# Feed-forward stages: the down products of the last eight hidden blocks placed at the end, token half 0 first, with the next norm's work on half 0 beside half 1

## The diff under test

The hidden buffers hold eight blocks instead of four. Down products of blocks 0 to 13 stay where they were. The loop over blocks 14 to 21 has gate and up products only; the four down tiles of those blocks are loaded after all gate and up tiles, their pieces are split two after block 20, two in block 21 and four after it. TensorE then makes the down products of token half 0 for all eight blocks, and after them those of half 1, first column half 0, then 1. In the next stage's head the norm of half 0 is finished before the sums of half 1, for three of the stages that follow a feed-forward stage in full (hybrid, ffn(3), mla) and for the even layer including its second norm. ffn(2) and ffn(5), which follow other stages, keep the old order.

```diff
--- before.py
+++ after.py
@@ -575,8 +575,8 @@
-            def __init__(self, m):
-                self.m = m
+            def __init__(self, m, ahead=True):
+                self.m, self.ahead = m, ahead
...
@@ -633,6 +633,8 @@
             def early(self, dve):
                 self.columns(dve)
                 self.add_first(dve)
+                if self.ahead:
+                    self.settle(dve, 0)
                 self.add_half(dve, 0)
...
+
+            def settle(self, dve, a):
+
+                self.inverse(dve, a, S_INV, S_SPREAD, a + 1)
+                for h in range(2):
+                    self.centre(a, half_row(h)).then_inc(normed_dve.sem, normed_dve.up())
...
             def dve(self, dve, split_lo, hi, lo):
                 self.add_half(dve, 1)
-                for a in range(TT):
-                    self.inverse(dve, a, S_INV, S_SPREAD, a + 1)
-                    for h in range(2):
-                        self.centre(a, half_row(h)).then_inc(normed_dve.sem, normed_dve.up())
+                for a in range(1 if self.ahead else 0, TT):
+                    self.settle(dve, a)
                 split_lo(0)
                 for c in range(4):
...
@@ -793,33 +799,51 @@
+            def settle(self, dve, a, n):
+
+                x = x_tok[:, a, :]
+                self.inverse(dve, a, S_INV, S_SPREAD, n)
+                nc.vector.scalar_tensor_tensor(out=x, in0=x, scalar=col(S_MEAN, a), in1=self.rows.g,
+                                               op0=ALU.add, op1=ALU.mult).then_inc(vstep.sem, vstep.up())
+                dve.wait_ge(vstep.sem, vstep.count)
+                nc.vector.scalar_tensor_tensor(out=x, in0=x, scalar=col(S_INV, a), in1=self.rows.b,
+                                               op0=ALU.mult, op1=ALU.add).then_inc(x_ready.sem, x_ready.up())
+                dve.wait_ge(x_ready.sem, x_ready.count)
+
+            def scaled_half(self, a, h):
+
+                return nc.vector.tensor_scalar(self.n[:, a, half_row(h)], x_tok[:, a, half_row(h)], col(S_RINV, a), None,
+                                               ALU.mult).then_inc(normed_dve.sem, normed_dve.up())
+
             def early(self, dve):
                 LayerNorm.add_first(self, dve)
+                dve.wait_ge(loaded[self.rows.slot], self.rows.need)
+                self.settle(dve, 0, 1)
                 LayerNorm.add_half(self, dve, 0)
+                self.inverse(dve, 0, S_RINV, S_RMS, 2)
+                for h in range(2):
+                    self.scaled_half(0, h)
 
             def early_act(self, act):
                 LayerNorm.early_act(self, act)
+                self.mean_square(act, 0)
 
             def dve(self, dve, split_lo, hi, lo):
                 LayerNorm.add_half(self, dve, 1)
-                dve.wait_ge(loaded[self.rows.slot], self.rows.need)
-                for a in range(TT):
-                    x = x_tok[:, a, :]
-                    self.inverse(dve, a, S_INV, S_SPREAD, a + 1)
-                    nc.vector.scalar_tensor_tensor(out=x, in0=x, scalar=col(S_MEAN, a), in1=self.rows.g,
-                                                   op0=ALU.add, op1=ALU.mult).then_inc(vstep.sem, vstep.up())
-                    dve.wait_ge(vstep.sem, vstep.count)
-                    nc.vector.scalar_tensor_tensor(out=x, in0=x, scalar=col(S_INV, a), in1=self.rows.b,
-                                                   op0=ALU.mult, op1=ALU.add).then_inc(x_ready.sem, x_ready.up())
-                dve.wait_ge(x_ready.sem, x_ready.count)
+                self.settle(dve, 1, 3)
                 self.rows.free(x_ready)
-                self.scaled(dve, split_lo, hi, lo, 2)
+                dve.wait_ge(spread_ready.sem, spread_ready.base + 4)
+                nc.vector.reciprocal(col(S_RINV, 1), col(S_RMS, 1)).then_inc(shift_ready.sem, shift_ready.up())
+                dve.wait_ge(shift_ready.sem, shift_ready.count)
+                self.scaled_half(1, 1)
+                split_lo(0)
+                for c in range(4):
+                    self.low(dve, hi, lo, c)
...
             def act(self, act, split_hi, hi):
                 self.spread(act, 1)
                 split_hi(0)
-                for a in range(TT):
-                    self.mean_square(act, a)
+                self.mean_square(act, 1)
                 act.wait_ge(shift_ready.sem, shift_ready.base + 1)
                 self.scaled_act(act, hi)
...
-        HELD = 4
+        LATE = 8
...
-            hh, hl = (t[:, :].rearrange("p (a t) -> p a t", a=HELD) for t in halves(room, "hidden", HELD * SEQ))
+            hh, hl = (t[:, :].rearrange("p (a t) -> p a t", a=LATE) for t in halves(room, "hidden", LATE * SEQ))
...
             for j in range(FT + 1):
                 if j % 2 == 0 and j < FT:
                     tiles.append([cols_tile(wg, j * P, 2 * P), cols_tile(wu, j * P, 2 * P)])
-                if j % 2 == 1:
+                if j % 2 == 1 and j <= FT - LATE:
                     tiles[-1].append(rows_tile(wd, (j - 1) * P))
+                if j == FT:
+                    for pair in tiles[(FT - LATE) // 2:]:
+                        pair.append(rows_tile(wd, 2 * tiles.index(pair) * P))
                 mod_at.append(mod_tiles(1) if j < n_mod else [])
                 if j == X_STEP and m:
                     x_rows = ln_rows(m - 1)
                 need = [(0, j), (1, j)] if j < FT else []
-                if j >= 1:
+                if 1 <= j <= FT - LATE:
                     need.append((2, j - 1))
+                if j == FT:
+                    need = [(2, jj) for jj in range(FT - LATE, FT)]
                 step = []
                 for part, jj in need:
                     tile = tiles[jj // 2][part]
...
                 head.act(act, split_hi, uh)
                 for j in range(FT):
-                    split_hi(j + 1)
+                    if j < FT - 1:
+                        split_hi(j + 1)
+                    else:
+                        split_hi(FT, 2, 4)
                     act.wait_ge(w_used.sem, w_used.base + up_n[j])
                     if j >= 1:
                         act.wait_ge(gate_summed.sem, gate_summed.base + j)
...
                     act.wait_ge(hf_ready.sem, hf_ready.base + j + 1)
-                    if j >= HELD:
-                        act.wait_ge(w_used.sem, w_used.base + down_n[j - HELD] + 1)
-                    nc.scalar.copy(hh[:, j % HELD, :], hf[:, j % 2, :]).then_inc(hh_ready.sem, hh_ready.up())
+                    if j >= LATE:
+                        act.wait_ge(w_used.sem, w_used.base + down_n[j - LATE] + 1)
+                    nc.scalar.copy(hh[:, j % LATE, :], hf[:, j % 2, :]).then_inc(hh_ready.sem, hh_ready.up())
+                    if j == FT - 2:
+                        split_hi(FT, 0, 2)
+                split_hi(FT, 4, LATE)
                 act.drain().then_inc(stage_done.sem, stage_done.up())
...
                 head.dve(dve, split_lo, uh, ul)
                 for j in range(FT):
-                    split_lo(j + 1)
+                    if j < FT - 1:
+                        split_lo(j + 1)
+                    else:
+                        split_lo(FT, 2, 4)
                     dve.wait_ge(gate_half.sem, gate_half.base + j + 1)
                     if j >= 2:
...
@@ -998,6 +1036,9 @@
                         mod_take(dve, reduce_at[j - 1])
                     if m and 0 <= j - X_STEP < TT:
                         scale_rows(dve, x_rows, j - X_STEP)
+                    if j == FT - 2:
+                        split_lo(FT, 0, 2)
+                split_lo(FT, 4, LATE)
                 if not m:
                     dve.wait_ge(inputs_in, 16 * len(late_inputs()))
                 dve.drain().then_inc(stage_done.sem, stage_done.up())
...
                 first_step()
-                for j in range(1, FT + 1):
+                for j in range(1, FT):
                     for n, part, jj, _, _ in steps[j]:
                         if part < 2 and (j > 1 or head.first_banks[part] == part):
                             summed = up_summed if part else gate_summed
@@ -1050,19 +1091,21 @@
                                 last = wide_product(PB[part], (hi[:, kt, :], lo[:, kt, :]), u2[:, kt, :], kt)
                             last.then_inc(w_used.sem, w_used.up())
                         else:
-                            if j in reduce_at:
-                                mod_reduce(pe, reduce_at[j])
                             pe.wait_ge(h_ready.sem, h_ready.base + jj + 1)
-                            late = jj >= FT - HELD
-                            for a in range(1 if late else TT):
+                            for a in range(TT):
                                 for h in range(2):
                                     last = down(jj, a, h)
                             last.then_inc(w_used.sem, w_used.up())
-                            if jj == FT - 2:
-                                for h in range(2):
```

(27 more changed lines are left out.)

## What the kernel has to compute

```python
def swiglu(u, w_gate, w_up, w_down):
    return (jax.nn.silu(u @ w_gate) * (u @ w_up)) @ w_down

def layer_norm(x, g, b):
    xf = x.astype(jnp.float32)
    mu = jnp.mean(xf, -1, keepdims=True)
    var = jnp.mean(jnp.square(xf - mu), -1, keepdims=True)
    return ((xf - mu) * lax.rsqrt(var + LN_EPS)).astype(x.dtype) * g + b

def first_block(...):
    for layer in range(DEPTH):        # DEPTH = 2
        mod = (cs @ mod_w[layer] + mod_b[layer]).reshape(bsz, N_SUB, 3, D_MODEL)
        x = adaln_sublayer(x, mod[:, 0], lambda u: 0.5 * swiglu(u, ...), ln_g[layer, 0], ln_b[layer, 0])
        ...                           # a mixer sublayer
        x = adaln_sublayer(x, mod[:, 2], lambda u: 0.5 * swiglu(u, ...), ln_g[layer, 2], ln_b[layer, 2])
```

## Baseline

| what | value |
| --- | --- |
| median of 3 runs | 1551.37 us (1549.98 to 1555.17) |
| profiled execution | 1555.45 us, span 1553.6 us |
| PE (TensorE matmul) busy | 1443.9 us, 93% |
| DVE (VectorE) busy | 1157.6 us, 75% |
| ACT (ScalarE) busy | 847.7 us, 55% |
| DMA | 306.16 MB, mean 197 GB/s |
| PE's idle time ahead of L425, ended by DVE x_tok L663 | 14.9 us, 8 times |
| PE's idle time ahead of the first L425 of the even layer, ended by DVE zT L756 | 8.19 us, 1205.73 us |
| PE's idle time ahead of L915, ended by DVE L981 | 10.2 us, 10 times |
| 200 to 232 us (end of ffn(0)) | PE 31.29, DVE 24.54, ACT 14.09 us busy, 282 GB/s |

### Its profile

How to read it: one execution, slowest core, us unless ns; L and a number is a source line. 1 busy time by engine, 2 the same in 40 slices (tenths; PEclk the granted TensorE clock), 3 DMA queues, 4 the chain that set the end, 5 groups by cost and what they waited for, 6 DMA issues and landing times. The chain is left out here.

```text
span 1553.6 us, 23401 instructions
## 1 busy us (share of the span) xinstructions
PE 1443.9 (93%) x8807; PEld 1243.5 (80%) x8807; DVE 1157.6 (75%) x2067; ACT 847.7 (55%) x1612; POOL 0.2 (0%) x4
## 2 busy tenths in 40 slices
PE   3999998997988999989999899899998999999988
PEld 3878888996867888878888786688886888798766
DVE  6888878877679888789888756796667656647564
ACT  1545445563456545465544556565455676666653
POOL 0000000000000000000000000000000000000000
PEclk9999999998999999999999999999999999999999
DMA  9989876740036888659887342477555446437200
GB/s 370 339 311 343 304 257 193 240 138 1 1 127 229 300 318 308 207 174 330 311 282 245 111 142 96 149 248 240 179 189 169 129 138 215 111 99 227 82 1 28
DMA packets 197382, 306.16 MB, mean 197 GB/s; under 512 B 10551, under 2 KB 158998, under 8 KB 197270
## 3 DMA queue, kind: packets, MB, share of 16 engines
q1 hardware_dynamic: 196464, 304.40, 57.5%
q10 hardware_dynamic: 806, 0.26, 0.1%
HBM read 303.59 MB, written 1.05 MB: 196 GB/s over the span
## 5 line engine op out<-in xcount | busy, mean ns | idle before, releaser
L915 PE MATMUL bank<-u_hi_lo,w_hi 128*128 128x512 f32 x1344 | 472.7, 396 | 10.2 <-DVE arena L981 10.2
L914 PE MATMUL bank<-u_hi_lo,w_lo 128*128 128x256 f32 x1176 | 327.9, 279 | 0.0
L970 DVE TENSOR_TENSOR w_lo<-weight_ring,w_hi 128x1024 fp32r<-128x1024 f32 x264 | 307.9, 1219 | 17.9 <-ACT w_hi L940 17.2
L915 PEld LDWEIGHTS bank<-u_hi_lo,w_hi 128*128 128x128 f32 x1344 | 246.1, 188 | 62.7 <-DVE arena L981 14.5
L940 ACT CAST w_hi<-weight_ring 128x1024 fp32r<-128x1024 f32 x264 | 260.5, 1047 | 39.8 <-DMA weight_ring<-in_ffn_w_gate_dram 26.9
L914 PEld LDWEIGHTS bank<-u_hi_lo,w_lo 128*128 128x128 f32 x1176 | 221.7, 189 | 7.3
L837 PE MATMUL bank<-src_hi,wp_hi 128*128 128x256 f32 (+2 forms) x672 | 191.6, 299 | 2.0 <-ACT src_hi L434 1.5
L837 PE MATMUL bank<-src_hi,wp_lo 128*128 128x256 f32 (+2 forms) x672 | 180.8, 284 | 0.0
L837 PE MATMUL bank<-src_lo,wp_hi 128*128 128x256 f32 (+2 forms) x672 | 180.7, 284 | 0.0
L353 DVE SCALAR_TENSOR_TENSOR zT<-weight_ring,silu_c,zT 128x1024 f32<-128x1024 f32 x126 | 161.5, 1282 | 4.6 <-DMA weight_ring<-in_mod_w_dram 1.9
L837 PE MATMUL bank<-w_hi,hidden_hi 128*128 128x512 f32 x352 | 140.6, 399 | 0.0
(11 more groups left out here) (382 smaller groups left out, 2313.8 us busy)
## 6 DMA issues: line engine op xcount, KB each, us to landing
weight_ring<-in_mod_w_dram SPq DMA_DIRECT2D x72, 1024.0 KB, 6.7
weight_ring<-in_ffn_w_gate_dram SPq DMA_DIRECT2D x44, 1024.0 KB, 5.9
weight_ring<-in_ffn_w_up_dram SPq DMA_DIRECT2D x44, 1024.0 KB, 5.5
weight_ring<-in_ffn_w_down_dram SPq DMA_DIRECT2D x44, 1024.0 KB, 8.2
weight_ring<-in_hyb_w_in_dram SPq DMA_DIRECT2D x16, 1024.0 KB, 8.1
weight_ring<-in_w_in_e_dram SPq DMA_DIRECT2D x16, 1024.0 KB, 8.0
weight_ring<-in_w_in_o_dram SPq DMA_DIRECT2D x13, 1024.0 KB, 6.5
weight_ring<-in_hyb_w_out_dram SPq DMA_DIRECT2D x4, 1024.0 KB, 4.8
```

Of the source, the lines that this page charges most:

```text
L914: nc.tensor.matmul(bank[:, 0:SEQ], w[1], u[:, 0:SEQ], start=False, stop=False, skip_group_check=True)
L915: last = nc.tensor.matmul(bank[:, :], w[0], u, start=kt == 0, stop=kt == KT - 1, skip_group_check=True)
L970: nc.vector.tensor_tensor(part_view(wl, n, part), raw, part_view(wh, n, part).bitcast(F32), ALU.subtract).then_inc(w_lo.sem, w_lo.up())
```

## Measured

Run time went up by 1.4%.

The kernel takes 1574.1 us after the change (1570.2 to 1576.5, four runs) against 1551.9 us before: a ratio of 1.0143, 95% interval 1.0123 to 1.0163. It is slower by 22 us.

A forecast was written before the change was run, and what follows sets the result against it. VectorE's 6.9 us a late block was to bound TensorE's 5.7; losses of 8 + 12 + 3 + 1 = 24 us, less 3 us given back, on 1551.9 us gave 1572 us, range 1557 to 1587.

The forecast's parts named there:

- taking one split out of the loop: Blocks 14 to 21: VectorE needs 8.1 - 1.2 = 6.9 us with modulation tiles, TensorE 5.7, so TensorE loses 1.2 us a block.
- The split of the loss over the stages: Feed-forward stages: losses of 8, 12, 3 and 1 us for ffn(0), ffn(3), ffn(2) and ffn(5), 24 us in sum.
- The price of six blocks at 1.2 us each: First and third feed-forward stages: six late blocks with modulation tiles each, 7 us lost a stage.
- the allowance of 2 us a stage for absorbed lag: Each feed-forward stage: about 2 us of VectorE's lag is absorbed without loss.
- the scaling of rows is the second burden: Blocks 18 and 19 of all but the first feed-forward stage: scaling residual rows adds 2.5 us to VectorE.
- The gain at the heads: Next stages' heads: norm of half 0 ahead gains about 1 us at the even layer only; plain LayerNorm waits for ScalarE.
- Shorter waits inside the blocks: Inside the blocks: shorter waits, together with the gain at the even layer's head, give back 3 us.

## Afterwards

### Why the prediction held, and where its terms missed

The prediction was 1572 us, between 1557 and 1587; the kernel took 1574.1 us against 1551.9 before.

The main cause, stated outright: eight blocks without down products leave TensorE 5.7 us of work a block, while VectorE still needs 7.0 us with a modulation tile, 7.0 us with a scaling of rows, 9.0 us with a tile and the taking of a gate and 9.5 us with a tile and a scaling, and the next gate product waits for VectorE's sum of its bank. With the late modulation sums and the scaling cut to 8 columns, and nothing else touched, the changed kernel took 1552.2 us, 22 us less; the kernel before, with the same cut, gained 5.7 us (1552.9 to 1547.3). That leaves 4.9 us of the change's cost to everything else. What VectorE didn't get done beside the down products was not given back: the tail that they moved into has 22 us of TensorE work a stage in which VectorE is busy for 12 to 15 us, but the waits had been paid by then.

Point by point:

- That taking one split out of the loop leaves VectorE 6.9 us a block against TensorE's 5.7 was right: the trace has 6.98 us from bank sum to bank sum in the first stage, and 5.74 us in the last stage once the scaling of rows is cut. The page's averages, TensorE 93% and VectorE 75% busy, hide this. The Trainium skill, in "Perfetto Trace Analysis" under "Identifying the Most-Contended Engine" and "Optimization Strategy", says to optimize the engine with the highest occupancy, and adds that a kernel can have several regimes in which that engine changes. The trace agrees with the second half: from 843 to 859 us, in the last blocks of ffn(3), VectorE was busy for 14.2 of 16 us and TensorE for 11.7.
- The split of the loss over the stages was mis-sized, though the sum was near. Forecast were 8, 12, 3 and 1 us for ffn(0), ffn(3), ffn(2) and ffn(5); measured from one next stage's mean of token half 1 to the following one, the traces show 4.25, 6.28, 4.17 and 2.66, 17.4 us against 24. The price of six blocks at 1.2 us each in ffn(0) and ffn(3) was too high, for three reasons. TensorE's block isn't always 5.7 us: block 14 still makes the down product of block 13 and takes 8.31 us from gate to gate in ffn(0), and after block 16 TensorE sums a unit of the modulation matrix over the partitions, 1.9 us, and the block takes 7.67 us; the sum of the forecast had no term for either. One block in four begins a new unit of modulation, and its first sum is a plain multiplication of 0.75 us where the others take 1.29, so that VectorE needed only 6.46 us there. And VectorE had to fall behind before TensorE waited: the first wait in ffn(0), 0.59 us, comes ahead of the gate of block 18. The other term that was off is the allowance of 2 us a stage for absorbed lag, which didn't hold for the last stage: two scalings of rows there cost 1.63 and 1.13 us of wait at once.
- That the scaling of rows is the second burden was right, and it weighs more than forecast (at most 8 us by the terms of the sum: 4 in ffn(3), 3 and 1 in ffn(2) and ffn(5)): with it alone cut the kernel took 1562.5 us, 11.6 us less, half of the loss for 2.5 us of VectorE work in two blocks of three stages (14.7 us in sum).
- The gain at the heads, forecast at about 1 us and only ahead of the even layer, was right in kind and size. In a plain LayerNorm the path runs through ScalarE's spread of half 1, and the reciprocal waits for it as before; from the end of the last down product to the next stage's first product the four heads have 5.93, 5.85, 5.93 and 10.58 us, before 5.98, 6.30, 6.38 and 11.57, 1.9 us in sum, of which 1 us at the even layer. With the old heads and eight late blocks the kernel took 1576.5 us, and its four heads have 5.87, 5.77, 6.28 and 11.53 us, so 1.2 of the 1.9 us are the new heads' and the rest came with the tail.
- Shorter waits inside the blocks, counted as part of 3 us given back, did not come: TensorE's waits on the bank sum grew from 10.2 to 23.0 us.
- What the prediction left out is the clock. In the changed kernel the two longest waits on a bank sum were followed by stretches at the lower clock. Windows of 4 us in ffn(3): busy time of PE, PEld, DVE, ACT, POOL, then the granted clock, the DMA share and GB/s.

```profile
843.00:847.00 4.00, 0.74 (x5) 0.38 (x3) 3.93 (x5) 0.37 (x1) 0.00 (x0) 1.00 0.99 393
847.00:851.00 4.00, 3.63 (x13) 3.16 (x14) 3.29 (x6) 2.72 (x4) 0.00 (x0) 0.58 0.20 76
851.00:855.00 4.00, 4.00 (x28) 3.57 (x26) 3.93 (x4) 0.74 (x2) 0.00 (x0) 1.00 0.00 0
855.00:859.00 4.00, 3.37 (x20) 3.05 (x20) 3.00 (x6) 1.60 (x3) 0.00 (x0) 0.78 0.93 307
```

After a wait of 3.63 us TensorE worked at 0.58 of full speed on average, that is mostly at the lower of its two levels (1.2 and 2.4 GHz): 13 products in 4 us where 1188 to 1192 us, gate and up products at full clock, has 24. This spell cost nothing that can be seen, because VectorE's cycle of 9.50 us (bank sums at 837.40, 846.90 and 856.40) was longer anyway: the slower products took up time in which TensorE would have waited. A second one followed at 857.6 us, when VectorE was no longer the limit; five steps of two products at 0.64 us instead of 0.35 are about 1.5 us, an estimate from the starts. That is why the waits alone don't add up to the loss: ffn(3) grew by 6.28 us, of which 3.1 us are longer waits on bank sums (7.5 us against 4.3) and 3.1 us are TensorE busy for longer with the same 1068 products (200.27 us against 197.18). With the scaling cut the stage's late blocks (829 to 869 us) are at full clock throughout, and the stage gained 5.73 us for 4.9 us of VectorE work. The Trainium skill, "TensorE: Matmul & The Clock Gate", section "HAM oscillation — how this bites in real kernels", describes a long wait between bursts of products after which the next burst starts at the low rate. The trace agrees: 0.57 in ffn(0) after 3.17 us, 0.58 here after 3.63 us.

In part the number was luck. The forecast took 24 us of loss and gave 3 us back; the traces show 17.4 us of loss in the four stages and 1 us back at the even layer, while the medians differ by 22.2 us. The two terms that were too large offset each other in part, and the rest of the agreement lies in the 5 us or so by which the medians differ more than the traces. That difference is not explained block by block: single executions of one kernel differ by 6 us and more (before: 1547.1 to 1558.6 over 19 runs), and the two profiled ones stood at opposite ends: slower than the timed runs of the kernel before in that set, and the fastest of the changed kernel.

### What to carry to other kernels

Before work is moved away from the busiest engine's loop, ask which other engine's work it was covering there: take the cycle of each engine in that stretch, with the extra jobs that ride on single iterations of either engine (a row scaling, a gate, a running sum, a sum over partitions), and not the averages of the page. An engine's idle time in a tail doesn't repay waits in the loop ahead of it. And a norm taken up early needs a tail at least as long as itself: in this kernel the same new heads were worth about 1 us beside 11 us of products (1.2 us in the traces) and cost 6.7 us beside 5.5 (1564.5 against 1557.8 us, with only four blocks late).

### What was not expected of the hardware

A wait of 3.17 or 3.63 us in the middle of a full stage was followed by a granted clock of 0.57 and 0.58 over the next 4 us, and by 0.58 and 0.50 after the same two waits with the heads of the kernel before. Lower clocks came after shorter waits too: with four late blocks ffn(3) has waits of 1.61 and 1.97 us, 9.5 us apart, and the clock over the 5 us behind the second was 0.66, with either kind of head. But the kernel before has waits of 1.38 and 1.63 us, 10.6 us apart, in the same stage, and the clock over the 5 us behind the second was 1.00; the waits of 1.63 and 1.13 us in ffn(5) of the changed kernel, 7 us apart, left it at 1.00 as well. The runs don't show where between these the difference lies. What such a spell costs depends on what bounds the block behind it: nothing that can be seen under VectorE's cycle of 9.50 us, and about 1.5 us, an estimate from the starts of the products, where TensorE was the limit again.
